# Two neighbouring heads in one score product, with keys laid out as zero-padded blocks of 128 rows

### What does this kernel compute?

```python
proj = h @ w_in
q = rms_norm_2(proj[..., :o1].reshape(b, s, A_HEADS, A_HEAD_DIM), q_gain)
k = rms_norm_2(proj[..., o1:o2], k_gain)
...
dots = jnp.einsum('bqhd,bsd->bqhs', qib, ki).astype(jnp.float32) * (IDX_DIM ** -0.5)
score = jnp.einsum('bqh,bqhs->bqs', wib.astype(jnp.float32) * (IDX_HEADS ** -0.5), jax.nn.relu(dots))
score = jnp.where(admiss[None], score, NEG)
_, idx = lax.top_k(score, n_top)
...
logits = jnp.einsum('bqhd,bqkd->bhqk', qb, kg).astype(jnp.float32) * (A_HEAD_DIM ** -0.5)
logits = logits + jnp.transpose(bias, (0, 3, 1, 2)).astype(jnp.float32)
logits = jnp.where(valid[:, None], logits, NEG)
p = jax.nn.softmax(logits, axis=-1).astype(vg.dtype)
return jnp.einsum('bhqk,bqkd->bqhd', p, vg)
```

### Which lines change?

Each key is written once, into the middle 64 of 192 columns whose outer 64 on either side are zero. Turning columns 64 to 191 gives a block with the key in the upper 64 rows and zeros below; turning columns 0 to 127 gives the key in the lower rows and zeros above. The two blocks stand side by side, so one product that contracts over 128 rows gives the scores of two neighbouring heads. GpSimd clears the padding. ScalarE takes the turned index keys out of their bank, VectorE the attention keys, now in two banks. The pairs of heads in a step become 2i and 2i + 1, in both attentions. TensorE waits for all six index sums ahead of the first attention.

```diff
-        qT2, qiT, kT2, kiT = cut(low, 0, KD, T), cut(low, 2048, 4, T), low[:, 3072:3328], low[:, 3328:3584]
-        kdup, kidup = cut(low, 3584, NT, P), cut(low, 3840, NT, P)
+        qT2, qiT = cut(low, 0, KD, T), cut(low, 2048, 4, T)
+        kpad, kipad = cut(low, 3072, NT, 3 * HD), cut(low, 3456, NT, 3 * HD)
+        kT2, kiT = cut(xnf, 512, 2, T), cut(xnf, 1536, 2, T)
...
         def pair_heads(i):
-            first = 4 * (i % 8 // 2) + i % 2
-            return slice(first, first + 3, 2)
+            return slice(2 * (i % 8), 2 * (i % 8) + 2)
...
+            pool.memset(low[:, 3072:3840], 0.0).then_inc(sem("pad_cleared"), 1)
...
+            act.wait_ge(*banks.filled("kiT"))
+            act.activation(kiT, bk("kiT")[:, :].rearrange("p (a b) -> p a b", a=2), ACT.Copy).then_inc(banks.drain_sem("kiT"), 1)
...
-            banks.wait_free(pe, "kkT")
-            for j, src in enumerate((kdup, kidup)):
-                for t in range(NT):
-                    last = pe.transpose(bk("kkT")[:, j * T + t * P:j * T + (t + 1) * P], src[:, t, :], ident)
-            end(last, "kkT")
-
-            pe.wait_ge(*drained("kkT"))
+            for name, src in (("kiT", kipad), ("kT", kpad)):
+                banks.wait_free(pe, name)
+                for half in range(2):
+                    for t in range(NT):
+                        last = pe.transpose(bk(name)[:, half * T + t * P:half * T + (t + 1) * P],
+                                            src[:, t, HD * (1 - half):HD * (3 - half)], ident)
+                end(last, name)
+
+            pe.wait_ge(*drained("kiT"))
             pe.wait_ge(*drained("qiT1"))
...
-                for j, h in enumerate(heads):
-                    p0 = HD * (h % 2)
-                    last = pe.matmul(bk(f"ix{g}")[:, j * n:(j + 1) * n], qiT[p0:p0 + HD, h // 2, t * P:(t + 1) * P],
-                                     kiT[p0:p0 + HD, 0:n], start=True, stop=True)
+                for j in range(0, len(heads), 2):
+                    last = pe.matmul(bk(f"ix{g}")[:, j * n:(j + 2) * n], qiT[:, heads[j] // 2, t * P:(t + 1) * P],
+                                     kiT[:, :, 0:n], start=True, stop=True)
...
-                for h in range(2):
-                    hh = head_at(i, h)
-                    p0 = HD * (hh % 2)
-                    pe.matmul(s[:, h * n:(h + 1) * n], qT2[p0:p0 + HD, hh // 2, t * P:(t + 1) * P], kT2[p0:p0 + HD, 0:n],
-                              start=(h == 0), stop=False, skip_group_check=True)
+                pe.matmul(s[:, 0:2 * n], qT2[:, i % 8, t * P:(t + 1) * P], kT2[:, :, 0:n], start=True, stop=False,
+                          skip_group_check=True)
...
             turn_queries(0)
             pe.wait_ge(sem("mask_r"), 1)
+            pe.wait_ge(sem("ix_used"), 6)
...
-            link(key_norm())
-            for half in range(2):
-                dve.tensor_copy(kdup[:, :, HD * half:HD * half + HD], pa[:, :, A_K:A_K + HD])
-                last = dve.tensor_copy(kidup[:, :, HD * half:HD * half + HD], pa[:, :, A_KI:A_KI + HD])
-            last.then_inc(sem("dup"), 1)
+            dve.wait_ge(sem("pad_cleared"), 1)
+            dve.tensor_copy(kipad[:, :, HD:2 * HD], pa[:, :, A_KI:A_KI + HD])
+            key_norm().then_inc(sem("dup"), 1)
...
-            dve.wait_ge(*banks.filled("kkT"))
-            dve.tensor_scalar(kT2, bk("kkT")[:, 0:T], vT[:, V_AK:V_AK + 1], None, ALU.mult)
-            dve.tensor_copy(kiT, bk("kkT")[:, T:2 * T]).then_inc(banks.drain_sem("kkT"), 1)
+            dve.wait_ge(*banks.filled("kT"))
+            dve.tensor_scalar(kT2, split(bk("kT")[:, :], 2), vT[:, V_AK:V_AK + 1], None, ALU.mult)\
+                .then_inc(banks.drain_sem("kT"), 1)
```

More of the change, by code:

```diff
@@ L478, in two_blocks @@
         held_back = banks.bank("pa20")
-        group("qiT0", "qiT1", "wi", "kkT", "ix0", "ix1", "ix2", "ix3", "ix4", "ix5",
+        group("qiT0", "qiT1", "wi", "kiT", "kT", "ix0", "ix1", "ix2", "ix3", "ix4", "ix5",
               among=[b for b in unscored if b != held_back])
@@ L520, in index_group @@
             if g < 2:
-                return 0, P, range(g, IDX_HEADS, 2)
-            first = 4 * ((g - 2) // 2) + g % 2
-            return 1, T, (first, first + 2)
+                return 0, P, range(4 * g, 4 * g + 4)
+            return 1, T, range(2 * (g - 2), 2 * (g - 2) + 2)
         def pair_heads(i):
-            first = 4 * (i % 8 // 2) + i % 2
-            return slice(first, first + 3, 2)
+            return slice(2 * (i % 8), 2 * (i % 8) + 2)
         def head_at(i, h):
-            return pair_heads(i).start + 2 * h
+            return pair_heads(i).start + h
         def pair_rows(j):
@@ L1548, in sa_scores @@
                 s = bk(f"saS{i}")
+                if i == 0:
+                    pe.wait_ge(*drained("kT"))
                 if i in (0, 4):
                     pe.wait_ge(*drained(f"q2T{i // 2 + 1}"))
-                for h in range(2):
-                    hh = head_at(i, h)
-                    p0 = HD * (hh % 2)
-                    pe.matmul(s[:, h * n:(h + 1) * n], qT2[p0:p0 + HD, hh // 2, t * P:(t + 1) * P], kT2[p0:p0 + HD, 0:n],
-                              start=(h == 0), stop=False, skip_group_check=True)
+                pe.matmul(s[:, 0:2 * n], qT2[:, i % 8, t * P:(t + 1) * P], kT2[:, :, 0:n], start=True, stop=False,
+                          skip_group_check=True)
                 if i % 8 == 0:
@@ L1947, in output @@
                     first = HD * head_at(i, 0)
-                    heads = token_out[:, i // 8, first:first + 3 * HD].rearrange("p (h d) -> p h d", d=HD)[:, ::2, :]
-                    dve.tensor_tensor(heads, split(bk(f"{pre}O{i}")[:, 0:2 * HD], 2),
+                    dve.tensor_tensor(split(token_out[:, i // 8, first:first + 2 * HD], 2), split(bk(f"{pre}O{i}")[:, 0:2 * HD], 2),
                                       at_r[:, i % 4, :].unsqueeze(2).to_broadcast([P, 2, HD]), ALU.mult)                        .then_inc(banks.drain_sem(f"{pre}O{i}"), 1)
@@ L2129, in key_norm @@
                 link(dve.reciprocal(hs[2][:, 0:NT], hs[1][:, 0:NT]))
-                return dve.tensor_tensor(view, view, hs[2][:, 0:NT].unsqueeze(2).to_broadcast([P, NT, HD]), ALU.mult)
+                dve.wait_ge(sem("pad_cleared"), 1)
+                return dve.tensor_tensor(kpad[:, :, HD:2 * HD], view, hs[2][:, 0:NT].unsqueeze(2).to_broadcast([P, NT, HD]),
+                                         ALU.mult)
             def query_sums(i):
```

### What does the profiler show before the change?

The page is one execution under the profiler, slowest core; times in us unless marked ns, Lnnn a source line. Parts: engine busy times, 40 slices in busy tenths (PEclk is TensorE's granted clock), DMA queues, the critical chain, the costliest instruction groups (busy, mean ns, idle before and its releaser), DMA issues.

```text
span 1856.4 us, 20911 instructions
## 1 busy us (share of the span) xinstructions
PE 1463.0 (79%) x8592; PEld 887.4 (48%) x8592; DVE 549.1 (30%) x917; ACT 397.8 (21%) x586; POOL 143.6 (8%) x110
## 2 busy tenths in 40 slices
PE   4998978766766666766767666599899997789999
PEld 1884542221222121221222212287799986779997
DVE  2585330000000000000000000454255556735554
ACT  3413300000000000000000000344334334753331
POOL 2660000000000000000000000034200000420000
PEclk7998968687787778777787778796799998999999
DMA  9666549999999999999999999750235543223552
GB/s 380 243 166 251 202 173 429 428 429 428 428 429 428 429 428 429 428 428 429 428 429 428 429 428 429 280 182 1 91 137 182 183 171 109 102 91 137 182 183 111
DMA packets 79490, 542.80 MB, mean 292 GB/s; under 512 B 6370, under 2 KB 9579, under 8 KB 51538
## 3 DMA queue, kind: packets, MB, share of 16 engines
q1 hardware_dynamic: 75728, 535.99, 71.0%
q0 software_dynamic: 2000, 5.77, 1.3%
q10 hardware_dynamic: 1714, 0.36, 0.1%
HBM read 541.01 MB, written 1.08 MB: 292 GB/s over the span
## 4 chain that ended last, share of the span: by engine, by line
PE 47%; DMA 44%; DVE 5%; ACT 2%; issue 1%; ACTq 0%; DVEq 0%
DMA ring<-in_w_down 21%; DMA ring<-in_w_up 21%; PE bank L1177 10%; PE bank L1178 10%; PE bank L1179 10%; PE bank L1472 3%; PE bank L1489 3%; PE bank L1399 1%; PE bank L1343 1%; DMA mid<-in_conv_w 1%; PE bank L1554 1%; PE bank L1362 1%; PE bank L1203 1%; PE bank L1287 1%; PE bank L1335 1%
## 5 line engine op out<-in xcount | busy, mean ns | idle before, releaser
L1472 PE MATMUL bank<-ring,low 128*32 128x512 f32 x2016 | 324.9, 790 | 157.3 <-DMA ring<-in_w_up 124.9
L1472 PEld LDWEIGHTS bank<-ring,low 128*32 128x32 f32 x2016 | 67.4, 132 | 398.9 <-DMA ring<-in_w_up 202.5
L1489 PE MATMUL bank<-ring,low 128*32 128x512 f32 x1008 | 177.1, 839 | 98.1 <-DMA ring<-in_w_down 91.1
L794 ACT ACTIVATE ring_parts<-ring 128x4096 fp32r<-128x4096 f32 (+4 forms) x51 | 167.0, 3280 | 209.5 <-DMA ring<-in_mlp_w_down 94.9
L1756 DVE TENSOR_TENSOR ring_parts<-ring,ring_parts 128x4096 fp32r<-128x4096 f32 (+3 forms) x38 | 158.6, 4180 | 149.0 <-ACT ring_parts L794 149.0
L973 ACT ACTIVATE low<-bank 128x512 f32<-128x512 f32 x16 | 9.6, 597 | 855.9 <-PE bank L1472 855.9
L1177 PE MATMUL bank<-feat_parts,ring_parts 128*128 128x256 f32 x608 | 175.9, 289 | 16.5 <-DVE feat_parts L1820 9.2
L1178 PE MATMUL bank<-feat_parts,ring_parts 128*128 128x256 f32 x640 | 184.2, 288 | 0.0
L1179 PE MATMUL bank<-feat_parts,ring_parts 128*128 128x256 f32 x640 | 184.1, 288 | 0.0
L2083 DVE TENSOR_TENSOR low<-low,bank 128x512 f32<-128x512 f32 x16 | 11.0, 687 | 472.4 <-PE bank L1472 472.4
L1489 PEld LDWEIGHTS bank<-ring,low 128*32 128x32 f32 x1008 | 33.1, 133 | 225.9 <-DMA ring<-in_w_down 145.2
(11 more groups left out here) (338 smaller groups left out, 2014.1 us busy)
## 6 DMA issues: line engine op xcount, KB each, us to landing
ring<-in_w_gate SPq DMA_DIRECT2D x64, 2048.0 KB, 25.8
ring<-in_w_down SPq DMA_DIRECT2D x63, 2048.0 KB, 26.1
ring<-in_w_up SPq DMA_DIRECT2D x62, 2048.0 KB, 24.3
ring<-in_mlp_w_up SPq DMA_DIRECT2D x16, 2048.0 KB, 8.0
ring<-in_mlp_w_down SPq DMA_DIRECT2D x16, 2048.0 KB, 7.8
ring<-in_w_mod SPq DMA_DIRECT2D x12, 2048.0 KB, 11.8
ring<-in_w_in SPq DMA_DIRECT2D x4, 2048.0 KB, 18.5
ring<-in_a_w_in SPq DMA_DIRECT2D x3, 2048.0 KB, 19.8
```

What stands on the lines that cost most here:

```text
L794: last = act.activation(high(n, width)[:, cs], loaded(n, width)[:, cs], ACT.Copy)
L1472: last = pe.matmul((GATE if i < 4 else UP)[32 * j:32 * j + 32, :], xsT[:, k, :], held(n, 2)[:, kk, 512 * j:512 * j + 512], start=(k == 0), ...
L1489: last = pe.matmul(TURN[32 * g:32 * g + 32, :], hidT[:, c, 32 * j:32 * j + 32], held(n, 4)[:, c, 512 * d:512 * d + 512], start=(j == 0 and ...
```

### How long did it take before?

| | us |
|---|---|
| Three runs | 1853.03, 1859.22, 1859.23 |
| Median | 1859.22 |
| Profiled execution | 1858.18 |
| Its span | 1856.4 |
| TensorE matmul busy | 1463.0 (79%) |
| VectorE busy | 549.1 (30%) |
| ScalarE busy | 397.8 (21%) |

### What was expected?

The prediction took TensorE as the bound around the change. It summed 3 us from fewer instructions and a shorter way to the index products, plus 21 us from the clock, less 2 us: 22 us, giving 1837 us, range 1831 to 1857.

### Faster or slower?

New time over old: 0.9854, so faster.

The changed kernel took 1827.45 us (median of four runs, 1826.25 to 1827.88) against 1856.12 us before on the same occasion (1845.48 to 1859.23): a ratio of 0.9854, 95% interval 0.9812 to 0.9897. The profiled execution took 1827.88 us, its span is 1826.1 us, and the mean granted clock over it is 0.866, against 0.841 before.

A forecast was written before the change was run, and what follows sets the result against it.

The forecast's parts named there:

- 2 us given back: Second token tile, first attention: VectorE and ScalarE, some 2 us a step, begin to bind and take a little back.
- The clock term: First attention's second token tile: filled rows raise the clock from 0.50 to 1.00, 21 us over eight steps; chance 0.6.
- The term for fewer instructions: Second token tile: two fewer weight loads and gaps save 0.15 us per step, 1.2 us over eight steps.
- The size of the second tile: First attention's second token tile: 21 us from the clock and 1.2 us from fewer loads, less 2 us taken back.
- The stretches around it: First token tile: about 1 us from fewer loads and gaps, part hidden by VectorE; no gain named for the output product.
- The way to the index products: Ahead of the index products: key copies of 0.48 and 0.34 us leave the chain, about 0.8 us saved.
- The feared slower end: First tile: fuller products let the clock fall earlier, or index keys come late behind ScalarE's weight copy; 1863 us.

### Why was the prediction right about the clock and too cautious in its size?

**The main cause.** The change is faster because score products over 128 rows let TensorE run the first attention at its higher clock. With these products alone put back to 64 rows and the rest of the change kept, the kernel took 1858.64 us, no better than before; with the score products of the kernel before alone widened to 128 rows it took 1829.79 us against 1858.86 us. In the second token tile the granted clock went from 0.50 (1.2 GHz) to 1.00 (2.4 GHz), and the tile from 47.77 to 24.86 us.

**The step that failed.** The forecast was 1837 us with 1831 us as its lower end, and the changed kernel took 1827.45 us. The term that was mis-sized is the gain in the attention and behind it. The prediction booked the clock, 21 us, for the second token tile alone; with 1.2 us for instructions and 2 us given back that is 20 us there, 1 us in the first tile and nothing in the output product. Measured were 22.9, 3.0 and 1.7 us. Two things were wrong in it: it put the clock at nothing outside the second tile, and it put 0.15 us a step on what the 64-row products cost besides the clock, two weight loads and gaps, where they cost 0.58 us.

**The clock term: right in kind.** The prediction read, from a second attention with 96 filled rows at clock 1.00 beside a first one with 64 rows at 0.50, that half-filled rows don't count as full activity, and gave this a chance of 0.6. That the rows decide, and not how busy the engine looks, is shown: at 64 rows it was busy for 47.35 of 47.80 us and stayed at 0.50; with the same products over 66 rows, each as quick as over 128, the kernel took 1849.05 us, with 128 rows 1829.79 us. What the rows hold doesn't matter here: with zero padding in half of them the kernel took 1827.45 us, with real keys in all of them 1829.79 us. The Trainium skill ("TensorE: Matmul & The Clock Gate", Part 1) says that a hardware monitor releases the clock by how busy TensorE has been of late, with the throttled state as the default. These traces agree on the two levels, 0.50 and 1.00, but busy time as the profile counts it did not release the clock; the measurement decides, and filled rows have to be read beside it.

**The term for fewer instructions: wrong.** The prediction put 0.15 us a step on two fewer weight loads and gaps. Cutting each product in two again, four instructions for two with 128 rows each, took 1826.51 us, and a step's scores 0.86 to 0.92 us against 0.86 to 0.91: at the higher clock the number is worth nothing. What is worth something is the 64-row form. At the low clock, four products of 64 rows take 2.00 us and the mask product behind them 0.72 us; over 128 or 66 rows they take 1.71 and 0.43 us. That is 0.58 us a step, where 0.15 was forecast. The time lies where the form changes, 0.29 us at the first 64-row product behind a full-row one and 0.29 us at the full-row product behind the last; in between, products start 0.43 us apart in either form. The Trainium skill (the same page, Part 3, on packing small matmuls) says that a weight load overlaps a running product only where their row groups differ. These traces don't agree, and the measurement decides: in both forms the loads of the later products, which use the same rows as the product before, run over it.

**The size of the second tile: 20 us forecast, 22.9 measured.** The forecast was 21 us for the clock and 1.2 us for the loads, less 2 us for VectorE and ScalarE. It halved a step's TensorE time; the scores went from 2.00 to 0.86 us and the mask product from 0.72 to 0.24 us, more than half, because the 0.58 us at the changes of form went too. VectorE and ScalarE took back less than the 2 us feared: TensorE's idle time in the tile grew from 0.45 to 1.66 us.

**The stretches around it: left out.** The prediction gave the first tile about 1 us and the output product nothing. In the kernel before, the clock was at 0.50 also from about 1248.4 to 1255 us in the first tile, and still for the first 3.8 us of the output product. These stretches gained 3.00 and 1.69 us. Against the changed kernel with 64-row score products, where the clock stayed low through the whole first tile, they gained 6.45 and 1.91 us. Whoever books a clock term has to book it for every stretch at the low level, not only for the longest.

**The way to the index products: 0.8 us forecast, 0.16 measured** from the first projection product to the first score product. The prediction let the two key copies of 0.48 and 0.34 us go from the chain; a ScalarE copy of 0.60 us came in their place. From the query transposes on the chain to the first index product it took 2.41 us for 2.97 (1220.66 to 1223.63 us before, 1217.38 to 1219.79 after). But the index products themselves grew from 5.10 to 5.43 us although their clock rose, which I put down to 64-row groups in alternate halves that had run side by side. With the index products alone put back to 64 rows, at the full clock, the first score product came 1.84 us nearer. The kernel took 1830.25 us then, so nothing of that showed in its time.

**The total.** 22 us were forecast, from 1859.22 us, and 28.7 measured against the kernel before on the same occasion (1856.12 us), or 31.8 against 1859.22. The range ended at 1831 us, 3.5 us too high. Of the 30.3 us between the two profiled spans, 25.9 are the attention, 1.7 the output product and 3.5 lie ahead of the changed code, where runs differ by that much anyway; 1.0 us goes back behind it. The feared slower end, a clock that falls earlier under fuller products, did not come in the changed kernel: the clock stayed at 1.00, also in a stretch of the first tile with TensorE busy for 1.07 of 2.00 us. That was in part luck. With 128 rows in the score products of the kernel before, and with 64 rows in the index products alone, it did fall in the first tile, for 7 and for 3 us, and came back; those kernels took 1829.79 and 1830.25 us. Nothing in the prediction told these cases apart.

**What stays open.** 64 rows (1860.23 us) and 66 rows (1849.05 us) differ by 11 us. The changes of form account for 0.58 us a step at the low clock, by estimate 4.6 us over the eight steps of the second tile; whether they also help to hold the clock down was not separated. Where the clock falls and returns was not predictable from these rows. In the profiled executions with 128-row scores it fell and came back in the attention of two kernels and never fell there in the other two. In the kernel before it came back in the first tile while 64-row products ran, and in the second it stayed at 0.50 for 51 us; why it came back the first time is open.

### What carries over to other kernels?

Where TensorE shows as fully busy at a granted clock of 0.50, look at the rows that its products fill before counting instructions: here, contracting over zeros to fill 128 rows doubled the arithmetic, left the streamed columns as they were, and was worth 1.5% of the kernel. In this kernel a single pair of 64-row heads between full-row products cost time at both changes of form, while 32 index products in one block, alternating between the halves, started within 3.0 us where full rows took 4.8. Estimate a clock term from a stretch of the same products at the other level, and for all stretches at the low level.

### What the hardware did that was not expected

- Four float32 products of 64 rows in the same half took 2.00 us for 256 columns each at the low clock, four of 66 or of 128 rows 1.71 us, and the product that follows them 0.72 against 0.43 us. The difference lies at the change between 64-row and full-row products, 0.29 us each way; the 64-row products themselves start 0.43 us apart like the others.
- At the full clock, 32 index products of 64 rows in groups that alternate between the halves started within 3.0 us (1219.2 to 1222.2), their 16 full-row counterparts with the same columns within 4.8 us (1219.8 to 1224.6).
- Behind the same idle gap, the clock fell within 2 us of the first 64-row score product with TensorE fully busy, and kept its level under the 128-row products of the changed kernel with TensorE busy for half of the time (1.07 of 2.00 us).
- With the score products of the kernel before over 66 rows, seven runs lay between 1835.01 and 1855.17 us; over 128 rows, four runs lay between 1829.32 and 1834.17 us. The mean granted clock of the seven runs lay between 0.843 and 0.860, and the three quickest had the highest.
